# Up stage of a SwiGLU FFN in split fp32: five of eight k-tile pairs with seven block products, two of four weight sums of each made on GpSimd

## The diff under test

`SEVEN` gets a fifth pair, so the pairs 1, 2, 3, 5 and 6 of chunks 1 to 10 take seven block products. GpSimd, which did nothing in the up stage but one load of gains, makes P and b12 + b22 of each such pair; VectorE makes R and Z. The sums have two buffers in turn (the second lies over `gpost`, whose loads move behind the up stage), so GpSimd waits for the low part of the sums two pairs back. Silu of the gate and the hidden product move two pairs ahead. The down stage keeps all four sums on VectorE; only its semaphore counts change (left out below, as is the new semaphore's declaration).

```diff
@@ -84,7 +84,7 @@
 
 MIX, MIX_END, MIX_FREED = mix_chunks()
 
-SEVEN = (1, 3, 5, 6)
+SEVEN = (1, 2, 3, 5, 6)
 SUMMED = UP_CHUNKS - 1
 DOWN_SEVEN = (9, 11, 13, 15, 17, 19)
 PLAIN = [q for q in range(DOWN_SLABS) if q not in DOWN_SEVEN]
@@ -95,6 +95,8 @@
 CONVERT = {0: (0,), 1: (1,), 2: (2,), 3: (3, 4), 4: (5,), 5: (6,), 6: (7,), 7: (8,), 8: (9,), 10: (10,)}
 SEVENS = len(SEVEN) * SUMMED + 2 * len(DOWN_SEVEN)
 ASUMS = len(SEVEN) + len(DOWN_SEVEN)
+UP_SUMS = 2 * len(SEVEN) * SUMMED
+SUMS = UP_SUMS + 8 * len(DOWN_SEVEN)
 COMBINES = SUMMED + 2
 SCRATCH = 2048
 DEEP = 2 * RING
@@ -133,7 +135,7 @@
         stat, _ = sb("stat", [P, 56])
         minus_half, _ = sb("minus_half", [P, 1])
         at[0] += -at[0] % WORD
-        wsum, _ = sb("wsum", [P, 3, CW])
+        wsum0, _ = sb("wsum0", [P, 3, CW])
         wsum_hi, _ = sb("wsum_hi", [P, 3, CW], f32r)
         res, _ = sb("res", [P, TT, D])
         act_hi, o_act = sb("act_hi", [P, NH, TT, 2, P], f32r)
@@ -147,6 +149,8 @@
         h_end = at[0]
         h_f, _ = sb("h_f", [P, FT, SEQ], over=o_hlo)
         gpost, o_gpost = sb("gpost", [P, D])
+        wsum1, _ = sb("wsum1", [P, 3, CW], over=o_gpost)
+        wsum = [wsum0, wsum1]
         at[0] += 4 * CW
         nat, o_nat = sb("nat", [P, TT, CW])
         sg, o_sg = sb("sg", [P, TT, CW])
@@ -171,8 +175,8 @@
         asum_hi, _ = sb("asum_hi", [P, len(SEVEN), 4, P], f32r)
         asum_lo, o_asum_lo = sb("asum_lo", [P, len(SEVEN), 4, P], f32r)
         asum, _ = sb("asum", [P, len(SEVEN), 4, P], over=o_asum_lo)
-        afull, _ = sb("afull", [P, TT, 2, P])
-        wsum_lo, _ = sb("wsum_lo", [P, 3, CW], f32r)
+        wsum_lo, o_wlo = sb("wsum_lo", [P, 3, CW], f32r)
+        afull, _ = sb("afull", [P, TT, 2, P], over=o_wlo)
         raw_deep, _ = sb("raw_deep", [P, DEEP - RING, SK * CW])
         assert at[0] <= o_hlo, at[0]
         at[0] = o_h
...
@@ -312,6 +317,22 @@
         def down_seven(f, half, i=0):
 
             return SEVENS * f + len(SEVEN) * SUMMED + len(DOWN_SEVEN) * half + i
+
+        def up_sums(f, c, i):
+
+            return SUMS * f + 2 * (len(SEVEN) * (c - 1) + i)
+
+        def down_sums(f, half, i):
+
+            return SUMS * f + UP_SUMS + 4 * (len(DOWN_SEVEN) * half + i)
+
+        def pool_sums(f, c, i):
+
+            return UP_SUMS * f + 2 * (len(SEVEN) * (c - 1) + i)
+
+        def wsum_of(group, i):
+
+            return wsum[(group + i) % 2]
 
         def combined_count(f, c, n):
 
@@ -459,7 +480,23 @@
             rstd, rpost = stat[:, RSTD:RSTD + 2], [stat[:, RPOST + t:RPOST + t + 1] for t in range(TT)]
             root(1, rstd)
 
-            pool.wait_ge(mm_done, UP_SLABS)
+            def first_sums(f):
+
+                def one(c, group):
+                    for i, q in enumerate(SEVEN):
+                        if not (f == 0 and isinstance(c, int) and c == 1 and i < 2):
+                            pool.wait_ge(wsumlo_ready, seven_before(f, c, i) - 1)
+                        g, u = raw_slot(2 * q, True)[0], raw_slot(2 * q + 1, True)[0]
+                        for j in 2 * q, 2 * q + 1:
+                            pool.wait_ge(raw_slot(j, True)[1], 16 * loads_in_up(f, c, j))
+                        b11, b12, b22 = g[:, 0:CW], u[:, 0:CW], u[:, CW:2 * CW]
+                        nc.gpsimd.tensor_tensor(wsum_of(group, i)[:, P_SUM, :], b11, b12, ALU.add).then_inc(pool_summed, 1)
+                        nc.gpsimd.tensor_tensor(b12, b12, b22, ALU.add).then_inc(pool_summed, 1)
+
+                return one
+
+            summed_chunks(pool.Fori, first_sums(0))
+            pool.wait_ge(wsumlo_ready, seven_before(0, SUMMED, len(SEVEN)))
             load_gpost(f1_post)
             root(2, rpost[0])
             root(3, rpost[1])
@@ -516,8 +553,10 @@
             root(6, rpost[1])
             for buf in range(2):
                 pool.wait_ge(acc_free[buf], MIX_FREED[buf])
+            root(7, rstd)
+            summed_chunks(pool.Fori, first_sums(1))
+            pool.wait_ge(wsumlo_ready, seven_before(1, SUMMED, len(SEVEN)))
             load_gpost(f2_post)
-            root(7, rstd)
             root(8, rpost[0])
             root(9, rpost[1])
             for s in (gpost_full, 48), (bias_full, 32 * HEADS):
@@ -667,12 +706,12 @@
                     act.wait_ge(h_psum, UP_CHUNKS * f + c + 1)
                     nc.scalar.activation(h_f[:, bass.ds(KB * c, KB), :], spare_blocks(group), ACT.Copy).then_inc(hf_ready, 1)
 
-                def weight_sums_hi(seven, opens):
-
-                    act.wait_ge(wsum_ready, 4 * seven + 4)
-                    if not opens:
-                        act.wait_ge(wsum_used, seven)
-                    nc.scalar.activation(wsum_hi[:], wsum[:], ACT.Copy).then_inc(wsumhi_ready, 1)
+                def weight_sums_hi(c, group, i):
+
+                    act.wait_ge(wsum_ready, up_sums(f, c, i) + 2)
+                    if not (f == 0 and i == 0 and isinstance(c, int) and c == 1):
+                        act.wait_ge(wsum_used, seven_before(f, c, i))
+                    nc.scalar.activation(wsum_hi[:], wsum_of(group, i)[:], ACT.Copy).then_inc(wsumhi_ready, 1)
 
                 def summed(c, group):
                     first = isinstance(c, int) and c == 1
@@ -681,16 +720,15 @@
                         hi(j, base + UP_SLABS * c + j - RING + 1, loads_in_up(f, c, j), deep=True)
 
                     for q in range(UP_SLABS // 2):
-                        seven = seven_before(f, c, SEVEN.index(q)) if q in SEVEN else None
                         hi_at(2 * q)
                         if q in SEVEN:
-                            act.wait_ge(wsum_ready, 4 * seven + 3)
+                            act.wait_ge(pool_summed, pool_sums(f, c, SEVEN.index(q)) + 2)
                         hi_at(2 * q + 1)
                         if q in SEVEN:
-                            weight_sums_hi(seven, first and f == 0 and q == SEVEN[0])
+                            weight_sums_hi(c, group, SEVEN.index(q))
                         if q == 0 and not first:
                             hidden_copy(c - 2, group)
-                        if q == 4 and not first:
+                        if q == 2 and not first:
                             gate_silu(c - 1)
                     act.wait_ge(wsum_used, seven_before(f, c, len(SEVEN)))
                     if first:
...
@@ -1176,26 +1214,35 @@
                                                              in1=comb[:, C11 + t, :], op0=ALU.mult, op1=ALU.mult)
                     ins.then_inc(hidden_ready, 1)
 
-                def weight_sums(seven, loads, j, opens, deep=False):
-
-                    if not opens:
-                        dve.wait_ge(wsumlo_ready, seven)
+                def last_sums(c, group, i):
+
+                    slab, both, before = raw_slot(2 * SEVEN[i], True)[0], wsum_of(group, i), up_sums(f, c, i)
+                    dve.wait_ge(pool_summed, pool_sums(f, c, i) + 1)
+                    b22 = raw_slot(2 * SEVEN[i] + 1, True)[0][:, CW:2 * CW]
+                    nc.vector.tensor_tensor(both[:, R_SUM, :], both[:, P_SUM, :], b22, ALU.add).then_inc(wsum_ready, 1)
+                    dve.wait_ge(wsum_ready, before + 1)
+                    nc.vector.tensor_tensor(both[:, Z_SUM, :], both[:, R_SUM, :], slab[:, CW:2 * CW], ALU.add).then_inc(wsum_ready, 1)
+
+                def weight_sums(half, i, n):
+
+                    seven, before = down_seven(f, half, i), down_sums(f, half, i)
+                    dve.wait_ge(wsumlo_ready, seven)
                     halves = []
-                    for n in j, j + 1:
-                        slab, full = raw_slot(n, deep)
-                        dve.wait_ge(full, 16 * loads)
+                    for m in n, n + 1:
+                        slab, full = raw_slot(m, False)
+                        dve.wait_ge(full, 16 * loads_behind_up(f, down0 + n))
                         halves += slab[:, 0:CW], slab[:, CW:2 * CW]
                     b11, b21, b12, b22 = halves
-                    nc.vector.tensor_tensor(wsum[:, P_SUM, :], b11, b12, ALU.add).then_inc(wsum_ready, 1)
-                    dve.wait_ge(wsum_ready, 4 * seven + 1)
-                    nc.vector.tensor_tensor(wsum[:, R_SUM, :], wsum[:, P_SUM, :], b22, ALU.add).then_inc(wsum_ready, 1)
+                    nc.vector.tensor_tensor(wsum0[:, P_SUM, :], b11, b12, ALU.add).then_inc(wsum_ready, 1)
+                    dve.wait_ge(wsum_ready, before + 1)
+                    nc.vector.tensor_tensor(wsum0[:, R_SUM, :], wsum0[:, P_SUM, :], b22, ALU.add).then_inc(wsum_ready, 1)
                     nc.vector.tensor_tensor(b12, b12, b22, ALU.add).then_inc(wsum_ready, 1)
-                    dve.wait_ge(wsum_ready, 4 * seven + 2)
-                    nc.vector.tensor_tensor(wsum[:, Z_SUM, :], wsum[:, R_SUM, :], b21, ALU.add).then_inc(wsum_ready, 1)
-
-                def weight_sums_lo(seven, low=wsum_lo):
+                    dve.wait_ge(wsum_ready, before + 2)
```

(29 more changed lines are left out.)

## The computation

```python
# x (1, 256, 2048) float32; D_FF = 5632; the layer is FFN, gated token mixing, FFN
def swiglu(x, wg, wu, wd):
    return (jax.nn.silu(x @ wg) * (x @ wu)) @ wd

f = swiglu(rmsnorm(h, ffn1_pre_g[l]), ffn1_wg[l], ffn1_wu[l], ffn1_wd[l])
h = h + FFN_RES_WEIGHT * rmsnorm(f, ffn1_post_g[l])
...                                 # attention and convolution branches, w_out
f = swiglu(rmsnorm(h, ffn2_pre_g[l]), ffn2_wg[l], ffn2_wu[l], ffn2_wd[l])
h = h + FFN_RES_WEIGHT * rmsnorm(f, ffn2_post_g[l])
```

## Where the time went without the edit

| | |
|---|---|
| time, median of 3 runs | 2070.5 us (2070.37 to 2070.84) |
| the profiled execution: its own time; span | 2071.07 us; 2069.3 us |
| TensorE (PE) busy | 2055.6 us, 99%, 9262 matmuls and transposes |
| VectorE (DVE) busy | 1762.5 us, 85% |
| ScalarE (ACT) busy | 1138.7 us, 55% |
| GpSimd (POOL) busy | 27.7 us, 1% |
| chain of waits | PE 97%, DVE 2% |
| granted TensorE clock | 0.999 of full |

### Profiler output for the unedited kernel

How to read it: one execution, slowest core, us unless ns; L and a number is a source line. 1 busy time by engine, 2 the same in 40 slices (tenths; PEclk the granted TensorE clock), 3 DMA queues, 4 the chain that set the end, 5 groups by cost and what they waited for, 6 DMA issues and landing times.

```text
span 2069.3 us, 26078 instructions
## 1 busy us (share of the span) xinstructions
PE 2055.6 (99%) x9262; PEld 1699.4 (82%) x9262; DVE 1762.5 (85%) x2137; ACT 1138.7 (55%) x1274; POOL 27.7 (1%) x54
## 2 busy tenths in 40 slices
PE   9999999999999999999999999999999999999998
PEld 8888888888888788888788888888888888888886
DVE  7999999999987758998687555579999999999885
ACT  6565665566555454444566444465656565665553
POOL 0000000000000000100000000000000000000000
PEclk9999999999999999999999999999999999999999
DMA  8666656655657566776555566566666566646564
GB/s 326 220 208 202 202 189 213 207 163 181 206 191 223 162 185 196 205 203 178 178 174 177 184 192 206 194 216 202 200 204 208 197 203 202 204 143 210 196 204 163
DMA packets 211995, 409.51 MB, mean 198 GB/s; under 512 B 15113, under 2 KB 15377, under 8 KB 211520
## 3 DMA queue, kind: packets, MB, share of 16 engines
q1 hardware_dynamic: 209904, 401.26, 60.0%
q0 software_dynamic: 1856, 7.01, 1.4%
q10 hardware_dynamic: 144, 0.04, 0.0%
HBM read 406.14 MB, written 2.11 MB: 197 GB/s over the span
## 4 chain that ended last, share of the span: by engine, by line
PE 97%; DVE 2%; ACT 0%; issue 0%; DMA 0%; SPq 0%; POOL 0%; DVEq 0%; ACTq 0%; POOLq 0%
PE banks L1580 95%; PE banks L1630 2%; DVE wlo L992 1%; DMA raw<-in_ffn_wg_dram 0%; DVE res L1047 0%; DVE h_lo L1272 0%; DVE act_lo L1060 0%; ACT act_hi L558 0%; DVE nat L1175 0%; ACT whi L543 0%; ACT h_hi L739 0%; POOL stat L455 0%; ACT comb L662 0%; DVE comb L1016 0%; SPq L368 0%
## 5 line engine op out<-in xcount | busy, mean ns | idle before, releaser
L543 ACT ACTIVATE whi<-raw 128x1024 fp32r<-128x1024 f32 x579 | 599.3, 1052 | 538.0 <-PE banks L1580 367.3
L992 DVE TENSOR_TENSOR wlo<-raw,whi 128x1024 fp32r<-128x1024 f32 x580 | 691.9, 1216 | 211.7 <-ACT whi L543 209.0
L1580 PE MATMUL banks<-whi,act_hi 128*128 128x512 f32 x1568 | 507.7, 395 | 1.3 <-DVE wlo L992 0.8
L1580 PE MATMUL banks<-whi,act_lo 128*128 128x512 f32 x1568 | 498.3, 389 | 0.0
L1580 PE MATMUL banks<-wlo,act_hi 128*128 128x512 f32 x1568 | 485.2, 389 | 0.0
L1580 PEld LDWEIGHTS banks<-whi,act_lo 128*128 128x128 f32 x1568 | 294.3, 188 | 62.1
L1580 PEld LDWEIGHTS banks<-wlo,act_hi 128*128 128x128 f32 x1568 | 294.2, 188 | 61.6 <-DVE wlo L992 0.3
L1580 PEld LDWEIGHTS banks<-whi,act_hi 128*128 128x128 f32 x1568 | 291.1, 188 | 63.2 <-issue 4.7
L543 ACT ACTIVATE whi<-raw_deep 128x1024 fp32r<-128x1024 f32 x176 | 183.0, 1053 | 171.9 <-DVE raw_deep L1192 161.1
L992 DVE TENSOR_TENSOR wlo<-raw_deep,whi 128x1024 fp32r<-128x1024 f32 x176 | 207.7, 1219 | 7.1 <-ACT whi L543 6.9
L1580 PE MATMUL banks<-whi,h_hi 128*128 128x512 f32 x560 | 179.6, 390 | 0.5 <-ACT whi L543 0.5
(11 more groups left out here) (244 smaller groups left out, 2267.1 us busy)
## 6 DMA issues: line engine op xcount, KB each, us to landing
raw<-in_ffn_wd_dram SPq DMA_DIRECT2D x176, 512.0 KB, 4.7
raw<-in_w_in_dram SPq DMA_DIRECT2D x160, 512.0 KB, 3.7
raw<-in_ffn_wg_dram SPq DMA_DIRECT2D x88, 512.0 KB, 3.7
raw_deep<-in_ffn_wg_dram SPq DMA_DIRECT2D x88, 512.0 KB, 3.7
raw<-in_ffn_wu_dram SPq DMA_DIRECT2D x88, 512.0 KB, 4.5
raw_deep<-in_ffn_wu_dram SPq DMA_DIRECT2D x88, 512.0 KB, 4.6
raw<-in_w_out_dram SPq DMA_DIRECT2D x32, 512.0 KB, 3.6
raw<-in_w_pw_dram SPq DMA_DIRECT2D x16, 512.0 KB, 3.6
```

Of the source, the lines that this page charges most:

```text
L543: nc.scalar.activation(whi[:, j % RING, 0:kts * width], src[:, 0:kts * width], ACT.Copy).then_inc(hi_ready, 1)
L992: nc.vector.tensor_tensor(wlo[:, j % RING, 0:n], raw_slot(j, deep)[0][:, 0:n], whi[:, j % RING, 0:n], ALU.subtract).then_inc(lo_ready, 1)
L1580: return nc.tensor.matmul(o, a, b, **kw)
```

## Measured

The edit cost 6.9% of the run time.

The changed kernel takes 2212.24 us (median of 4, 2211.85 to 2213.24) against 2070.67 us for the kernel before on the same chip: a ratio of 1.0685, 95% interval 1.0672 to 1.0698, or 142 us slower. The profiled execution spans 2210.6 us.

A forecast was written before the change was run, and what follows sets the result against it. VectorE, held up by GpSimd's adds, was to bound the up-stage chunks: 38.7 us of work, 9 of stops and 0.6 idle give 48.3 us, +138 us over 20 chunks on 2070.5. Predicted 2209 us, between 2110 and 2265.

The forecast's parts named there:

- Two limits close together: Up-stage chunks with weight sums: TensorE and VectorE (40.82 us of work) both fill the 41.4 us, and both move.
- The gain on TensorE: Up stages: one more seven-product pair saves three matmuls per chunk, 0.66 us, or 13 us over 20 chunks.
- the best way out that was named: If GpSimd's adds delay VectorE under about 0.2 us each, TensorE's 40.7 us limits: 2057 us; faster had chance 0.15.
- The mechanism: Up stages: GpSimd's moved adds and VectorE instructions reading two SBUF tiles exclude each other, as with earlier selects.
- The price of an add: Each GpSimd add holds VectorE up for 0.80 us from two tiles of 512 columns, taken as 0.9 us.
- The estimate of 1.1 us an add: The skill's about 2.6 cycles an element at 1.2 GHz; the sum by it would be near +180 us.
- The sum per chunk: VectorE in an up-stage chunk: 38.7 + 9 + 0.6 us idle gives 48.3 us, 6.9 us over 41.4.

## Afterwards

### Why the prediction was right

The main cause of the 142 us: GpSimd's adds and VectorE's instructions that read two SBUF tiles exclude each other. 200 adds of 128x512 made VectorE busy for 181.4 us longer than 200 pairs of memsets in their place did (1912.4 against 1731.0 us), in a stage where VectorE had 0.6 us in 41.4 to spare before the change and 2.2 us in 41.5 with the memsets. With the memsets the kernel took 2068.15 us, with the adds 2212.24 us. The adds on GpSimd cost without the fifth pair too: with four pairs as before and GpSimd adding, the kernel took 2114.4 us.

- Two limits close together. The argument was that TensorE and VectorE both filled a chunk of 41.4 us, so that any load on VectorE shows at once. This held: with all adds on VectorE and none on GpSimd, the fifth pair made a chunk 45.73 us long (against 41.69) and the kernel 2151.45 us, with 3 matmuls fewer and a net 4.2 us of VectorE work more per chunk. That kernel also had the second buffer of the sums and the earlier silu, but so had the one with memsets, at 2068.15 us.
- The gain on TensorE, 13 us if GpSimd's adds were nearly free. The matmuls did go (60 records fewer), but this step missed: with memsets the kernel came to 2068.15 us, 2.5 us under the kernel before and not 13. The waits in that trace point to the neighbouring pairs, which share one buffer of high parts; that would be the 0.5 us a chunk that came back, and it is not tested. So the best way out that was named, 2057 us, could not have been reached by free adds alone.
- The mechanism, that the two engines exclude each other, read from two GpSimd selects that ran beside VectorE's subtractions in the mixing stage before. It was right. The Trainium skill, SBUF — State Buffer (§ SBUF: two separate sides), states it as an exclusive lock on a shared port pair, for VectorE instructions with two SBUF inputs only against a GpSimd instruction that reads SBUF. The traces agree in three ways: the add beside two subtractions that read SBUF added 1.07 us to them, the add beside VectorE adds that read PSUM added nothing (0.68 and 0.69 us), and memsets of 0.53 us, which read nothing, left the subtractions at 1.22 us. In one way they differ: the same section of the Trainium skill says that the engine that starts first has the ports for the whole instruction and blocks the other fully. A GpSimd multiplication that takes 1.49 us alone stopped VectorE for 0.41 us only, and here the measurement decides.
- The price of an add, taken as 0.9 us: twice the selects' 0.78 ns a column makes 0.80, rounded up for a fixed part. The mean is 0.907 us, so the size came out, but by luck, as it is made of other parts. One multiplication with a single input stretched a subtraction by 0.41 us, as 512 columns at 0.78 ns would; an add stretched it by 1.07, 2.6 times and not twice as much. The estimate of 1.1 us an add from the Trainium skill, GPSIMD Engine Reference (§ Reconciling with measured numbers), is nearer to that. By it the kernel would have been some 180 us slower, not 142. The mean is lower because in 18 of the 20 chunks one add of the ten fell on instructions that read PSUM, which the prediction had not foreseen. In one such chunk nine adds cost 9.5 us together and the tenth nothing.
- The sum per chunk: 38.7 us of VectorE's own work, 9 of stops and 0.6 idle gave 48.3 us, against 48.50 measured. VectorE's own work was 39.3 us with the memsets, the stops 9.1 in the mean, and 0.3 us stayed idle. Over 20 chunks 138 us were forecast, against 136 from the pace of the chunks and 142 in all. The agreement to 3 us in 2212 is better than its terms deserve.

What stays open: 5 us of the 142 are not in twenty times the mean chunk. They lie in the up stages too, most of them (3.8 us) between the start of the second FFN and the end of its second chunk; what makes these longer is not shown. A second buffer for the high parts wasn't tried.

### What to carry to other kernels

Before work is moved to an idle GpSimd, look at what VectorE reads at that moment. If it is full of instructions with two SBUF inputs, a GpSimd add of 128x512 takes about 1 us from it, more than the 0.6 us that the same add takes on VectorE (four in a row took 2.53 us), and the move makes things worse: the five pairs took 2151 us with all adds on VectorE and 2212 us with two of the four sums on GpSimd. Neither half of the change pays by itself, as four pairs with GpSimd adding took 2114 us and the kernel before 2071 us. By these traces such GpSimd work would be free beside VectorE instructions that read PSUM, and so would work that only writes; a kernel that places it so wasn't tried. Read its cost from VectorE's stretched lengths, not from GpSimd's busy share of 18%.

### What the runs showed of the hardware

- GpSimd memsets cost VectorE nothing: 400 of 128x512, 0.53 us each, left VectorE's subtractions at 1.219 us.
- A GpSimd multiplication with one SBUF input stops VectorE far less than an add with two: 0.31 us against 0.91 us in the mean, over 200 of each, though by GpSimd's own rows the multiplication is the longer one (at least 1.49 us, the add at least 1.28 us).
- VectorE instructions with one operand in PSUM and one in SBUF are not stretched by a GpSimd add: 0.67 to 0.69 us for 128x512, in 18 chunks.
- The length of a GpSimd row holds the wait for VectorE's instruction: adds took from 1.28 to 2.81 us, depending on how long the VectorE instruction in front still ran.
